# Moving the products with the values in a fused RWKV-7 and windowed-attention block

### What is the reference?

```python
D_MODEL = 2048; SEQ = 1024; HEAD_DIM = 64; RWKV_HEADS = 16; ATTN_Q_HEADS = 16
WINDOW = 128; BLOCK = 128; GQA_GROUP = 8

# recurrence, per head
def step(S, inp):
    r_t, w_t, k_t, v_t, kk_t, b_t = inp
    sa = -jnp.einsum('bhvk,bhk->bhv', S, kk_t)
    S = S * w_t[:, :, None, :] + sa[..., None] * b_t[:, :, None, :] + v_t[..., None] * k_t[:, :, None, :]
    y = jnp.einsum('bhvk,bhk->bhv', S, r_t)
    return S, y

# attention, window 128, sinks, ALiBi
prob = jax.nn.softmax(jnp.concatenate([s, sink], axis=-1), axis=-1)[..., :-1]
o = jnp.einsum('bnhgqk,bnkhd->bnqhgd', prob, vw).reshape(B, T, ATTN_WIDTH)
return o * jax.nn.silu(g)

# the layer
proj = (rmsnorm(x, norm_gain[l]) @ w_in[l]).astype(f32)
mix = jnp.concatenate([y_rwkv, y_attn], axis=-1).astype(x.dtype)
x = x + mix @ w_out[l]
```

### What does the change do?

For the 14 intervals other than the last but one of each half, the products with the values are issued at 19 between G and the state products, three quarters later. In all 16 intervals their two groups change places: the products over half a block of keys (64x64) come first, those over a whole block (128x64) second, with the flags that open and close the accumulation moved along. VectorE reads their sum at 21 (was 18), multiplies the next gate into `sa` at 24 (was 22), and waits for the products' end before it writes `gt`, which lies over the transposed probabilities. SyncE stores the result at 22 (was 20).

```diff
+def values_with_state(i):
+    return i % PAIRS != PAIRS - 2
...
-                    if at == 20:
+                    if at == (22 if values_with_state(i) else 20):
                         sp.wait_ge(mixa_ready, i + 1)
                         sp.dma_start(scr["MIX"][PAIRS + n, :, cols], sa[:]).then_inc(mixa_stored, 16)
...
-                    if at == (25 if last_of_half(j) else 22):
+                    if at == (25 if last_of_half(j) else 24):
                         dve.wait_ge(ga_sig, j + 1)
                         dve.wait_ge(mixa_stored, 16 * j)
                         then(nc.vector.tensor_tensor(sa[:], g, sig, ALU.mult))
...
                     dve.sem_inc(mt_ready, 1)
+                    dve.wait_ge(o_full, i + 1)
                     for c in range(2):
                         ins = nc.vector.tensor_tensor(
                             gt[:, :, c], qr[:, :, 3 * c],
...
-                    if at == 18:
+                    if at == (21 if values_with_state(i) else 18):
                         attended(i)
...
                         for sub in range(2):
-                            add(b, sub, 0, vs[:, b + 1] if sub else va[:, own - 1, kv], 0, b + sub == 0, False)
-                            add(b, sub, 1, va[:, own, kv] if sub else vs[:, b + 1], 2, b + sub == 0, False)
+                            add(b, sub, 0, vs[low, b + 2] if sub else va[low, own, kv], 1, b + sub == 0, False)
+                            add(b, sub, 1, va[high, own - 1, kv] if sub else vs[high, b], 1, b + sub == 0, False)
...
                         for sub in range(2):
-                            add(b, sub, 0, vs[low, b + 2] if sub else va[low, own, kv], 1, False, True)
-                            add(b, sub, 1, va[high, own - 1, kv] if sub else vs[high, b], 1, False, True)
+                            add(b, sub, 0, vs[:, b + 1] if sub else va[:, own - 1, kv], 0, False, True)
+                            add(b, sub, 1, va[:, own, kv] if sub else vs[:, b + 1], 2, False, True)
...
                         pe.wait_ge(z_read, i + 1)
-                        values(i)
+                        if not values_with_state(i):
+                            values(i)
                         pe.wait_ge(s_read, 2 * i + 2)
                         pe.wait_ge(x_back, 2 * 16 * (i + 1))
                         under(i)
...
                         mm.then_inc(mg_full, 1)
+                        if values_with_state(i):
+                            values(i)
                         for b in range(NB):
                             for c in range(2):
                                 for hh in range(2):
```

### Where does the old version spend its time?

One profiled execution on the slowest core, in us unless ns is written; L12 is line 12 of the kernel. 1 busy time (PEld: TensorE's weight loads), 2 busy tenths in 40 slices (PEclk: granted clock), 3 DMA queues, 4 the chain that ended last, 5 costly groups with the idle time before them and its releaser, 6 DMA issues.

```text
span 1826.7 us, 37369 instructions
## 1 busy us (share of the span) xinstructions
PE 1802.0 (99%) x14510; PEld 1478.1 (81%) x14510; DVE 1249.5 (68%) x2254; ACT 832.6 (46%) x1725; POOL 478.4 (26%) x1093
## 2 busy tenths in 40 slices
PE   8999999999999999999999999999999999999997
PEld 6778888888888887888888888888888788888886
DVE  5876777777767687667777777777777854345435
ACT  7544445353535355444453545353535553242334
POOL 0014233241505060142333415150506060100110
PEclk9999999999999999999999999999999999999999
DMA  8633333333333335333333333333333543466546
GB/s 301 197 92 90 92 96 87 96 91 91 99 91 93 92 93 176 110 90 92 96 86 97 91 95 95 89 93 90 90 94 107 167 135 105 132 203 201 167 127 225
DMA packets 200289, 217.09 MB, mean 119 GB/s; under 512 B 98864, under 2 KB 104112, under 8 KB 199472
## 3 DMA queue, kind: packets, MB, share of 16 engines
q1 hardware_dynamic: 199248, 213.97, 40.9%
q10 hardware_dynamic: 864, 0.73, 0.1%
HBM read 192.61 MB, written 22.02 MB: 118 GB/s over the span
## 4 chain that ended last, share of the span: by engine, by line
PE 80%; POOL 6%; DVE 5%; DMA 3%; issue 2%; SPq 1%; ACT 1%; DVEq 0%; ACTq 0%; POOLq 0%
PE psum L1387 59%; POOL sub_io L607 3%; POOL sub_t L605 3%; PE psum L1662 3%; PE psum L1664 3%; PE psum L1663 3%; PE psum L1372 2%; PE psum L1505 1%; DVE w_lo L915 1%; PE psum L1445 1%; PE psum L1654 1%; PE psum L1538 1%; PE psum L1473 1%; PE psum L1618 1%; DMA sub_l<-scratch_L 1%
## 5 line engine op out<-in xcount | busy, mean ns | idle before, releaser
L1387 PE MATMUL psum<-x_hi,w_hi 128*128 128x512 f32 x1888 | 764.3, 405 | 7.4 <-DVE x_lo L924 6.2
L1387 PE MATMUL psum<-x_hi,w_lo 128*128 128x512 f32 x1888 | 739.0, 391 | 0.0
L1387 PE MATMUL psum<-x_lo,w_hi 128*128 128x512 f32 x1888 | 736.8, 390 | 0.0
L915 DVE TENSOR_TENSOR w_lo<-w_raw,w_hi 128x512 fp32r<-128x512 f32 x522 | 367.2, 705 | 431.2 <-ACT w_hi L659 402.3
L659 ACT ACTIVATE w_hi<-w_raw 128x512 fp32r<-128x512 f32 x522 | 326.1, 629 | 668.7 <-PE psum L1387 502.4
L1387 PEld LDWEIGHTS psum<-x_hi,w_hi 128*128 128x128 f32 x1888 | 355.4, 188 | 92.7 <-DVE w_lo L915 9.9
L1387 PEld LDWEIGHTS psum<-x_hi,w_lo 128*128 128x128 f32 x1888 | 355.0, 188 | 77.4
L605 POOL TENSOR_TENSOR sub_t<-sub_l,sub_io 128x60 f32<-128x60 f32 (+24 forms) x496 | 192.8, 389 | 855.7 <-DMA sub_l<-scratch_L 818.1
L1387 PEld LDWEIGHTS psum<-x_lo,w_hi 128*128 128x128 f32 x1888 | 356.0, 189 | 67.0 <-issue 0.5
L607 POOL TENSOR_TENSOR sub_io<-sub_io,sub_t 128x60 f32<-128x60 f32 (+24 forms) x496 | 206.8, 417 | 38.8
L1662 PE MATMUL psum<-w_hi,x_hi 128*128 128x512 f32 x256 | 100.4, 392 | 1.3 <-DVE w_lo L915 1.2
(11 more groups left out here) (273 smaller groups left out, 2089.8 us busy)
## 6 DMA issues: line engine op xcount, KB each, us to landing
w_raw<-in_w_in SPq DMA_DIRECT2D x408, 256.0 KB, 2.7
w_raw<-in_w_out SPq DMA_DIRECT2D x64, 256.0 KB, 2.7
w_raw<-in_w_rows SPq DMA_DIRECT2D x50, 256.0 KB, 2.8
stage<-in_w_rows SPq DMA_DIRECT2D x30, 256.0 KB, 2.8
sub_l<-scratch_L SPq DMA_DIRECT2D x16, 384.0 KB, 4.2
stage<-in_x_t SPq DMA_DIRECT2D x20, 256.0 KB, 4.2
stage<-scratch_MIX SPq DMA_DIRECT2D x19, 256.0 KB, 4.3
late<-in_x_t SPq DMA_DIRECT2D x16, 256.0 KB, 3.9
```

Of the source, the lines that this page charges most:

```text
L915: nc.vector.tensor_tensor(w_lo[gq % SPLIT][:], w_raw[raw_of(gq)[0]][:], w_hi[gq % SPLIT][:].bitcast(F32), ALU.subtract).then_inc(w_ready, 1)
L1387: mm = nc.tensor.matmul(psum[:, bank_of(s)], wt[gq % SPLIT][:, cols], xx[:, c], start=(c == 0 and wt is w_hi and xx is x_hi), stop=(c == K ...
```

### How long did it take before?

| | |
|---|---|
| median of 3 runs | 1825.74 us (1824.85 to 1826.1) |
| profiled execution | 1828.84 us, its span 1826.7 us |
| granted TensorE clock | 0.999 |
| TensorE (PE) busy | 1802.0 us, 99% |
| VectorE (DVE) busy | 1249.5 us, 68% |
| ScalarE (ACT) busy | 832.6 us, 46% |
| GpSimd (POOL) busy | 478.4 us, 26% |
| products with the values (L1505) | 1,024 of 218 to 270 ns |
| masked product under the inverses (L1547) | 512 of 218 to 238 ns |

### What was expected?

TensorE, busy for 99% of the span, was taken to set the time. The terms -2.7 + 6.2 + 3 gave +6.5 us, of which 5 was taken: 1830.8 us, range 1823.3 to 1836.

### What happened to the run time?

The kernel now needs 0.85% more time.

The changed kernel took 1840.72 us (median of 4 executions, 1840.32 to 1843.23), the kernel before 1825.92 us on the same chip (4 executions, 1824.85 to 1826.62). The ratio is 1.0085, with a 95% interval from 1.0073 to 1.0097: slower by 0.85%, some 15 us. The profiled execution's span is 1841.0 us (before: 1826.7), the granted clock is 0.999 in both, and the DMA bytes and instruction counts are equal. TensorE's busy time is even 1.3 us less. So the loss is in waits.

What follows compares the result with a forecast made beforehand.

Steps and rivals of the forecast that it cites:

- have quarters to spare: VectorE's moved gate product and SyncE's later store: claimed to have enough room, so no cost was counted.
- The store's delay: SyncE's later store of the result: claimed to have quarters to spare, so no cost was counted.
- The spared tile changes: TensorE, ahead of the masked product: values no longer force tile changes; about 0.19 us saved 14 times, 2.7 us.
- The shift of TensorE against what does not move with it: Corner and products with the inverses: TensorE comes 2.15 us earlier and waits for late weights and VectorE; 6.2 plus 3 us.
- three intervals that already waited: Waiting intervals that the change includes: each should wait about 2.1 us more for VectorE's inverses' write, 6.2 us in all.
- the eleven others: Intervals where VectorE's write ends mostly only 0.6 us ahead of TensorE: 0 to 1.3 us each, some 3 us.
- The strongest other way: Transfers in time, VectorE catches up, spared tile changes remain: end at 1822 us; faster by over 0.2% had chance 0.15.

### Why the prediction missed the size

The prediction was 1830.8 us, with a range up to 1836 us; the change took 1840.72 us, against 1825.92 us before. The direction was right, for one of two causes. The other cause, which alone makes some 9 to 10 of the 15 us of loss, was ruled out in one clause. (TensorE's stream has 16 intervals of 24 quarters, a quarter being 12 projection products; the numbers 16 to 24 and 1 to 3 below are quarters, and 24 of one interval is 0 of the next.)

**The main cause, and the step that failed: a gate product of VectorE moved from quarter 22 to 24.** The prediction put this at nothing: it said that VectorE's moved product and the later store "have quarters to spare". That is true of what the product needs and of who needs it, and false of what stands behind it in VectorE's queue. At 24 VectorE begins a row of work for TensorE: output, bonus, centring, masks, the shift of the gate. ScalarE's sigmoids follow in order, and TensorE's transposes at 3 wait for the second of them. Before the change this row was just in time, with about 0.1 us of room, so it showed no wait. With 0.8 us more in it, TensorE's transposes start 0.7 us later in 13 intervals and 0.5 us later in the first, 9.6 us in all. Moving that product alone, in the kernel before, made it 10.5 us slower (1836.09 for 1825.61 us); putting it one quarter earlier, at 23, in the changed kernel left 6.0 us of loss (1833.37 for 1827.37 us); putting the gate product, VectorE's read of the values' sum and SyncE's store back near their old places left 6.2 us (1831.77 for 1825.61 us). So some 9 to 10 of the 15 us are this product's, though the change is named for another. The store's delay was rightly put at nothing: with the product at 23 and the store still late, the 9.6 us were gone from the trace.

**The spared tile changes: right, a little too small.** It was put at 0.19 us in each of 14 intervals, 2.7 us; the two steps that it read, 0.15 and 0.14 us against 0.06, give 0.17. The traces give 0.24 us for the two places of the values, 3.4 us in all, and 0.5 us more right behind them.

**The shift of TensorE against what does not move with it: right in mechanism, near in sum, wrong in its parts.** With the values gone from 16, TensorE reaches the corner of the inverses (17) and the products with the inverses (18) 2.16 us earlier (forecast: 2.1), and VectorE, which must write the inverses' last part before 18, is held up by weights that land late behind the transfers of the inverses. The prediction gave 6.2 us to three intervals that already waited and 3 us to the eleven others, 9.2 us in all. The traces give 10.3 us of longer steps from 16 to 18: 2.2 us in those three and 8.1 us in the other eleven. That the sums are so close is in part luck. Intervals 2, 6, 9 and 11 were late in the profile before, and 1, 2, 6, 9 and 12 in that of the kernel with the gate product alone moved and TensorE's order unchanged, so rows of one profile name the place better than the interval. With the gate product, the read and the store back the kernel is 6.2 us slower than before (ratio 1.0031); the prediction's sum, which had nothing in it for these three, was 6.5 us, of which it kept 5. That these waits are VectorE's order, and not the transfers themselves, is shown by putting its write of the inverses' last part ahead of one weight split and one tile read in the same 14 intervals: with the gate product, read and store back too, the kernel took 1825.94 us for 1827.37 us before (0.9991), and the step from the corner to the products with the inverses was undelayed in all 14. The same edit in the other two intervals, where TensorE soon needs that tile read, cost 1 to 4.5 us in each.

**A wait that was given no price of its own** is the corner's, 2.9 us of the 10.3: it needs VectorE's copy at 16, which stands behind a split too. The profile before has none of it; every version with the values moved has 2.9 to 4.8 us. But the profiled execution of the kernel with the gate product alone moved, an unusually long one, has 4.2 us of it with the values in their old place, so the move is not its only cause. No run here took it away, so that it comes from the split is argued from the timeline and not shown.

**The strongest other way** that was named, an end at 1822 us with VectorE catching up, did not come. With the gate product back and VectorE's write of the inverses' last part put first in the 14 intervals, the kernel only reached the time of the kernel before.

### What carries over to other kernels?

When a small piece of an in-order engine's work moves, ask what stands behind it at the new place and who waits for the last of that, not only whether its own inputs and readers have time. A chain that shows no wait can be just in time: compare the end of its last link with the start of the bottleneck's instruction (here 0.1 us of room) before adding work to it (here a product of 0.7 us). And moving work of the bottleneck engine to a later place within a period saves nothing there by itself, but brings all between the two places forward by its length, so everything that feeds those places must have that much room.

### What did the runs show beyond the forecast?

A wait's length in the list of waits is less than the delay that it caused: in the changed kernel's profile the transposes at 3 show 0.54 us and started 0.70 us late, and 12 waits of 9.7 us at the products with the inverses stand for steps from the corner that are together 11.6 us above the undelayed 3.3 us. "Perfetto Trace Analysis" in the Trainium skill, section Tensor Engine Instruction, says that a matmul's end is estimated by the profiler; that fits, as idle time is counted from such an end, while steps between starts need no end at all.

Waits near late transfers vary within one program. With the gate product alone moved, and TensorE's order unchanged, the profiled execution had 7 us more of them at the corner and at the products with the inverses than the kernel before, and took 8.6 us more than the median of its own executions.
